# Layer 2's first modulation third computed inside layer 1's feed-forward part, and the norms shared by two engines

### Which function is being tuned?

```python
mod = silu(c) @ w_ada[l] + b_ada[l]                 # w_ada[l]: 2048 x 12288
sh_a, sc_a, g_a, sh_f, sc_f, g_f = split(mod, 6)
h = rmsnorm(x, ng[0]) * (1 + sc_a) + sh_a
proj = h @ w_in[l]                                  # 2048 x 5024
...                                                 # attention, convolution, RWKV scan, side by side
x = x + g_a * rmsnorm(concat @ w_out[l], ng[1])
h = rmsnorm(x, ng[2]) * (1 + sc_f) + sh_f
ff = (silu(h @ w_gate[l]) * (h @ w_up[l])) @ w_down[l]   # inner width 5632
x = x + g_f * rmsnorm(ff, ng[3])
```

### What does the change do?

1. Layer 2's stage 0 no longer multiplies. Its 64 ada chunks are loaded and multiplied in blocks 1 to 8 of layer 1's feed-forward part, one behind every three chunks there, a tile per block (`ada_in`, `place`). They accumulate in bank 6; DVE copies the bank at the block's end, and `turn_rows` into bank 7 stands behind chunk 15 of the next block.
2. The down products use banks 0 and 1 in place of 6 and 7, in both layers, with waits for the gate's reading of them (`ff_g`) and for their own adds (`dn_out`).
3. Layer 2's 22 parameter DMAs are issued by ACT behind layer 1's second norm, ahead of its feed-forward part; DVE clears `prm` there.
4. In each of the four norms ACT applies scale and shift to the second sequence's pieces, DVE to the first's; DVE still writes both low parts.
5. The loop over layers is written out in Python on every engine, and layer 1's feed-forward loop too. Buffers `xs` and `tf` serve all norms.

```diff
+        def ada_in(l, j):
+            return l + 1 < LAYERS and 1 <= j <= ADA_EARLY
+        def place(l, j, i):
+            if i >= FFN_CHUNKS:
+                j, i = j + 1, i - FFN_CHUNKS
+            return ffn_base(l, j) * 4 + i + (i // 3 if ada_in(l, j) else 0)
...
-            with sp.Fori(0, LAYERS) as l:
+            for l in range(LAYERS):
...
-                with sp.Fori(0, 8) as i:
-                    load_tile(ql + Q_ADA01 + i * 2, wada, i * NW)
+                if l == 0:
+                    with sp.Fori(0, 8) as i:
+                        load_tile(ql + Q_ADA01 + i * 2, wada, i * NW)
...
+                    for j in range(1, FF_TILES):
+                        for i in range(FFN_CHUNKS):
...
+                            load(0, place(l, j, i), src)
+                            if ada_in(l, j) and i % 3 == 2:
+                                a = i // 3
+                                load(0, place(l, j, i) + 1, wnext[:, 2 * a:2 * a + 2, (j - 1) * NW:j * NW])
...
-            def norm(it, tf):
+            def norm(it, tf, sh):
+                act.wait_ge(nt_m, it + 1)
                 for b in range(8):
                     g, kq = b % 2, b // 2
-                    act.wait_ge(nt_f, it * 8 + (b + 1))
+                    if g == 0:
+                        act.wait_ge(nt_T, it * 8 + (b + 2))
+                        if kq:
+                            act.wait_ge(nt_lo, it * 8 + b)
+                        for j in range(4):
+                            k = 4 * kq + j
+                            e = act.activation(tf[:, 1, j * P:(j + 1) * P], bank[5 + b % 4][:, j * P:(j + 1) * P], ACT.Identity,
+                                               bias=modT[:, sh, k, 1:2], scale=modT[:, sh + 1, k, 1:2])
+                        e.then_inc(nt_fa, 1)
+                        act.wait_ge(nt_f, it * 4 + (kq + 1))
+                    else:
+                        act.wait_ge(nt_fa, it * 4 + (kq + 1))
                     act.activation(actH[:, 4 * kq:4 * kq + 4, g * P:(g + 1) * P],
...
-                squares(xs1, x)
-                parameters(l)
+                squares(xs, x)
+                if l == 0:
+                    parameters(l)
...
+                norm(l * 2 + 1, tf, 3)
+                if l + 1 < LAYERS:
+                    parameters(l + 1)
                 ffn(l)
...
                     if b >= 4:
-                        pe.wait_ge(nt_f, it * 8 + (b - 3))
+                        pe.wait_ge((nt_f, nt_fa)[g], it * 4 + (kq - 1))
...
+                def block_with_ada(j):
+                    for i in range(FFN_CHUNKS):
+                        at = place(l, j, i)
+                        if i == 0:
+                            pe.wait_ge(ff_g, l * FF_TILES + j)
+                            pe.wait_ge(dn_out, l * (4 * FF_TILES) + j * 4 - 1)
+                        if i == CPT:
+                            pe.wait_ge(dn_out, l * (4 * FF_TILES) + j * 4)
+                            turn(j - 1)
...
+                        pe.wait_ge(lo_ready, (sl + S_FFN - 2 + 6 * j) * 4 + (i + 1))
...
+                        e.then_inc(chunk_used, 1)
+                        if i % 3 == 2 and ada_in(l, j):
+                            if i == 2:
+                                pe.wait_ge(rows_out, 2 + 8 + (j - 1))
+                            ada_chunks(0, at + 1, at + 2, 6, 2 * (i // 3))
+                        if i == 2 * CPT - 1 and ada_in(l, j - 1):
+                            turn_rows(rows1[:, 0], 7).then_inc(ada_post, 1)
...
-                for b in range(8):
-                    g, kq = b % 2, b // 2
+                for b in range(0, 8, 2):
+                    kq = b // 2
                     dve.wait_ge(nt_T, it * 8 + (b + 1))
...
-                        e = TS(tf[:, b % 2, j * P:(j + 1) * P], bank[4 + b % 4][:, j * P:(j + 1) * P],
-                               modT[:, sh + 1, k, g:g + 1], modT[:, sh, k, g:g + 1], ALU.mult, ALU.add)
+                        e = TS(tf[:, 0, j * P:(j + 1) * P], bank[4 + b % 4][:, j * P:(j + 1) * P],
+                               modT[:, sh + 1, k, 0:1], modT[:, sh, k, 0:1], ALU.mult, ALU.add)
                     e.then_inc(nt_f, 1)
-                    if b:
-                        low(b - 1)
-                low(7)
+                    low(b)
+                    low(b + 1)
...
+                        e = TT(out, out, bank[(0 if n % 2 == 0 else 4) + g][:], ALU.add)
...
-                norm(l * 2 + 1, tf2, 3, 2)
+                norm(l * 2 + 1, tf, 3, 2)
+                if l + 1 < LAYERS:
+                    dve.memset(prm[:, 0], 0.0).then_inc(prm_zero, 1)
                 ffn(l)
```

More of the change, by code:

```diff
@@ L81 @@
 COLS = COL_B + 6 * KT
-VSTEPS, FSTEPS = 70, 27
+VSTEPS, FSTEPS = 68, 27
 BARS = 7
@@ L581, in turned, with high @@
                                        bank[4 + g][:].rearrange("p (k t) -> p k t", k=4), ACT.Copy).then_inc(ff_hi, 1)
+                def high(j, i0, i1):
+                    for i in range(i0, i1):
+                        at = place(l, j, i)
+                        before = place(l, j, i - LEAD) if i >= LEAD else at - LEAD
+                        act.wait_ge(raw_full[at % SLOTS], 16 * (at // SLOTS + 1))
+                        act.wait_ge(chunk_used, before + 1 + SLOTS)
+                        act.activation(hiW[:, i % LEAD], rawW[:, at % SLOTS], ACT.Copy).then_inc(hi_ready, 1)
                 hi(ql + Q_FFN, 4, 12)
                 gate(ql + Q_FFN, 0)
[L585 to L593, removed]
+                hi(ql + Q_FFN + 2, 4, 12 if not ada_in(l, 1) else 8)
+                if l + 1 < LAYERS:
+                    high(1, 0, 4)
+                    for j in range(1, FF_TILES):
+                        high(j, 4, 12)
+                        act.wait_ge(ff_u, l * FF_TILES + j)
+                        act.wait_ge(chunk_used, place(l, j, CPT - 1) + 1 + SLOTS)
+                        for g in range(2):
+                            act.activation(sg[:, g], bank[g][:], ACT.Sigmoid).then_inc(ff_s, 1)
+                        turned(j - 1)
+                        high(j, 12, 28)
+                else:
+                    with act.Fori(1, FF_TILES) as j:
+                        qb = act.snap(ql + (Q_FFN - 2) + j * 6)
+                        hi(qb, 4, 12)
+                        act.wait_ge(ff_u, l * FF_TILES + j)
+                        gate(qb, j)
+                        turned(j - 1)
+                        hi(qb + 2, 4, 12)
+                        hi(qb + 4, 4, 12)
                 turned(FF_TILES - 1)
-                hi(ql + (Q_FFN + 4 + 6 * (FF_TILES - 1)), 4, 8)
+                hi(ffn_base(l, FF_TILES - 1) + 6, 4, 8)
             act.wait_ge(c_in, 32)
@@ L675, in _ @@
             pool.memset(s0bd[:], 0.0).then_inc(rw_s0, 1)
-            with pool.Fori(0, LAYERS) as l:
+            for l in range(LAYERS):
                 pool.wait_ge(sq_in, l * 8 + 2)
@@ L1111, in turn, with products @@
                         e.then_inc(ff_T, 1)
+                def products(out, H, L, i, slot, first, last):
+                    mm(out, H, hiW[:, i[0] % LEAD, i[1]], first, False)
+                    mm(out, H, loW[:, slot, i[1]], False, False)
+                    return mm(out, L, hiW[:, i[0] % LEAD, i[1]], False, last)
                 def down(s, j):
@@ L1151, in _ @@
             pe.wait_ge(cs_done, 5)
-            with pe.Fori(0, LAYERS) as l:
-                ql = pe.snap(l * Q_LAYER)
-                with pe.Fori(0, 4) as i:
-                    ada(pe.snap(ql + Q_ADA01 + i * 4), pe.snap(l * 8 + i * 2))
+            for l in range(LAYERS):
+                ql = kept(pe, l * Q_LAYER)
+                if l == 0:
+                    with pe.Fori(0, 4) as i:
+                        ada(kept(pe, ql + Q_ADA01 + i * 4), kept(pe, l * 8 + i * 2))
                 pe.wait_ge(par_rows, l * (13 * 16) + 13 * 16)
```

229 lines of the change are left out of this document (151 added, 78 removed).

### Where does the old version spend its time?

One profiled execution on the slowest core, in us unless ns is written; L12 is line 12 of the kernel. 1 busy time (PEld: TensorE's weight loads), 2 busy tenths in 40 slices (PEclk: granted clock), 3 DMA queues, 4 the chain that ended last, 5 costly groups with the idle time before them and its releaser, 6 DMA issues.

```text
span 3153.0 us, 48841 instructions
## 1 busy us (share of the span) xinstructions
PE 2871.3 (91%) x17315; PEld 2176.1 (69%) x17315; DVE 1646.6 (52%) x2172; ACT 1094.0 (35%) x1377; POOL 165.9 (5%) x209
## 2 busy tenths in 40 slices
PE   6899788889899999999878997888898999999997
PEld 1578555567688888888615785555677888888885
DVE  0466545444655555555515655555356555555554
ACT  0244322224344444444203443222234444444442
POOL 1000111110000000000010001111000000000000
PEclk9999988889899999999989998888898999999998
DMA  9765666645366666666496655666454666666662
GB/s 363 240 181 157 199 205 215 215 149 186 114 187 187 190 188 187 189 190 186 140 319 218 176 162 177 216 216 216 162 160 137 187 190 187 188 190 187 186 190 90
DMA packets 317241, 600.57 MB, mean 190 GB/s; under 512 B 23184, under 2 KB 29288, under 8 KB 316584
## 3 DMA queue, kind: packets, MB, share of 16 engines
q1 hardware_dynamic: 309488, 592.90, 59.3%
q10 hardware_dynamic: 7608, 5.60, 0.6%
HBM read 595.28 MB, written 3.15 MB: 190 GB/s over the span
## 4 chain that ended last, share of the span: by engine, by line
PE 76%; issue 10%; DVE 6%; DMA 5%; ACT 1%; POOL 1%; DVEq 1%; SPq 0%; ACTq 0%; POOLq 0%
PE bank L758 74%; DMA rawW<-in_w_ada 5%; PE bank L1110 1%; DVE xs L1291 1%; DVE AE L1495 0%; DVE ksq L1469 0%; DVEq L286 0%; SPq L335 0%; DVE BF L1495 0%; DVE tf L1272 0%; POOL qst L667 0%; DVE cs L1453 0%; DMA out_new_v<-proj 0%; PE bank L1042 0%; DVE x L1293 0%
## 5 line engine op out<-in xcount | busy, mean ns | idle before, releaser
L1219 DVE TENSOR_TENSOR loW<-rawW,hiW 128x1024 fp32r<-128x1024 f32 x592 | 724.9, 1226 | 737.0 <-ACT hiW L376 736.6
L376 ACT ACTIVATE hiW<-rawW 128x1024 fp32r<-128x1024 f32 x592 | 627.1, 1061 | 962.6 <-PE bank L758 960.6
L758 PE MATMUL bank<-hiW,actH 128*128 128x512 f32 (+1 forms) x2304 | 901.0, 391 | 18.3 <-DVE loW L1219 15.8
L758 PE MATMUL bank<-loW,actH 128*128 128x512 f32 (+1 forms) x2304 | 893.8, 388 | 0.0
L758 PE MATMUL bank<-hiW,actL 128*128 128x512 f32 (+1 forms) x2304 | 893.6, 388 | 0.0
L758 PEld LDWEIGHTS bank<-hiW,actH 128*128 128x128 f32 x2304 | 435.9, 189 | 109.0 <-DVE loW L1219 16.0
L758 PEld LDWEIGHTS bank<-hiW,actL 128*128 128x128 f32 x2304 | 435.3, 189 | 89.1
L758 PEld LDWEIGHTS bank<-loW,actH 128*128 128x128 f32 x2304 | 435.8, 189 | 87.8 <-issue 1.0
L758 PE MATMUL bank<-rawW,csR 128*32 128x512 f32 x1536 | 321.6, 684 | 107.5 <-DMA rawW<-in_w_ada 51.5
L758 PE MATMUL bank<-hiW,ffH 128*128 128x512 f32 x704 | 281.5, 400 | 3.2 <-DVE ffL L1589 3.2
L758 PE MATMUL bank<-hiW,ffL 128*128 128x512 f32 x704 | 280.9, 399 | 0.0
(11 more groups left out here) (246 smaller groups left out, 2264.4 us busy)
## 6 DMA issues: line engine op xcount, KB each, us to landing
rawW<-in_w_ada SPq DMA_DIRECT2D x384, 512.0 KB, 7.9
rawW<-in_w_gate SPq DMA_DIRECT2D x176, 512.0 KB, 3.7
rawW<-in_w_up SPq DMA_DIRECT2D x176, 512.0 KB, 3.7
rawW<-in_w_down SPq DMA_DIRECT2D x176, 512.0 KB, 3.6
rawW<-in_w_in SPq DMA_DIRECT2D x144, 512.0 KB, 3.6
rawW<-in_w_out SPq DMA_DIRECT2D x64, 512.0 KB, 3.6
rawW<-in_w_in SPq DMA_DIRECT2D x16, 160.0 KB, 2.3
x<-in_x_prompt SPq DMA_DIRECT2D x1, 1024.0 KB, 8.3
```

The source lines that it names most:

```text
L376: act.activation(hiW[:, c % LEAD, :, 0:width], rawW[:, c % SLOTS, :, 0:width], ACT.Copy).then_inc(hi_ready, 1)
L758: return pe.matmul(out, a, b, start=start, stop=stop, skip_group_check=True)
L1219: TT(loW[:, slot, :, 0:width], rawW[:, slot, :, 0:width], hiW[:, c % LEAD, :, 0:width].bitcast(F32), ALU.subtract).then_inc(lo_ready, 1)
```

### What were the times without the change?

| | |
|---|---|
| median of 3 runs | 3153.46 us (3147.15 to 3154.85) |
| the profiled execution | 3154.8 us, its span 3153.0 us |
| PE busy | 2871.3 us (91%) |
| DVE, ACT, POOL busy | 52%, 35%, 5% |
| layer 2's stage 0 on the PE | from 1583.9 to 1674.5 us of the span |
| a feed-forward block | 66.9 us, 10 in each layer |

### What happened to the run time?

Run time stayed within half a per cent, up by 0.45%.

The changed kernel takes 3165.96 us (median of 6 runs, 3163.59 to 3171.58), the kernel before, beside it, 3152.43 us (6 runs, 3147.15 to 3154.85): 1.0045 times as long, 95% interval 1.0034 to 1.0056. It is slower by some 0.4%. The forecast was 3158 us, with 3142 to 3171 as the range. The two profiled executions lie 8.8 us apart (spans 3161.8 and 3153.0 us), and what follows splits these 8.8 us. The profiled one is the fastest of the changed kernel's six runs and the slowest of the other's; so 5 us of the 13.5 between the medians lie in the spread of the runs, and no trace here splits them.

A forecast was written before the change was run, and what follows sets the result against it. The PE bounds feed-forward blocks, loads bound layer 2's stage 0. Terms -79.7 - 3.9 + 74.2 + 7.0 + 7.1 = +4.7 us took the profiled 3154.8 to 3159.5; forecast 3158 us, range 3142 to 3171.

The forecast's parts named there:

- layer 2's stage 0: Start of layer 2: of 96.5 us only 16.8 stay, with POOL's scaling as longest step; 79.7 us go.
- 64 ada chunks: Layer 1's feed-forward blocks: each chunk adds 1.16 us to a PE without idle time, 74.2 us in all.
- eight turnings: Layer 1's feed-forward blocks: eight turns of a tile, each costing 0.87 us like eight transposes, add 7.0 us.
- layer 1's feed-forward entry with its norm: ACT's 22 DMA issues make the fifth chunk 4.8 us late, half clock behind adds 2.3: together 7.1 us.
- three other norms, to the first product or turn: Norms shared by ACT and DVE: first product after 6.3 us in place of 7.6; three norms win 3.9 us.
- The drain rival: Feed-forward blocks: each switch between 128 and 32 columns empties the PE, 1.31 us a chunk, 3168 us; chance 0.20.
- Weights fetched ahead: Feed-forward blocks: PE loads weights of chunk and next matmul under running matmuls, 0.88 us a chunk, 3140 us; chance 0.20.
- ACT's issues cost nothing: Layer 1's feed-forward entry: issues at half the time or enough chunks in hand, -1.3 for 7.1, 3150 us; chance 0.15.
- The step that failed: RWKV stage: no term in the sum, so its passes were taken as unchanged, at 0 us.
- other engines and loads in the blocks: Layer 1's feed-forward blocks: more loads, DVE's bank copy and new waits put at nothing; 8 to 10 us if waits showed.

The follow-up runs named there:

- four-strip chunks: Changed kernel with the PE's RWKV loop written out, each lone ada chunk as four 256-column matmuls in four strips: 3102.36 us against 3130.15.

### Why was the prediction right, and where it was not?

The range held and the sum was close: +4.7 forecast, +8.8 between the profiled executions. In the medians it is 13.5 us, past the prediction's own mark of 3163 us for "slower", to which it gave a chance of 0.30, for other reasons. That the sum came within 4 us is in part luck: misses of both signs cancel. Term by term, from starts of the same instructions in both traces:

| term | forecast | measured |
|---|---|---|
| layer 2's stage 0 | -79.7 | -79.8 |
| layer 1's feed-forward end, with its residual | 0 | -0.8 |
| 64 ada chunks | +74.2 | +76.9 |
| eight turnings | +7.0 | +7.0 |
| layer 1's feed-forward entry with its norm | +7.1 | +7.1 |
| three other norms, to the first product or turn | -3.9 | -5.0 |
| layer 2's projection, behind its norm | 0 | -1.5 |
| RWKV passes, layer 1 and layer 2 | 0 | +10.3, -3.5 |
| start and end | 0 | -1.9 |

- *Stage 0.* As forecast, with POOL's scaling as its bound: 16.7 us for 16.8. The experiment with DVE's scaling shows that this bound is a choice.
- *The chunk.* 1.20 us for 1.16: 0.09 ahead, 0.99, 0.10 behind, and 0.02 not placed. The number was right and one reason half seen. The prediction said that a single chunk does not get the 0.43 of chunks in a run; that this is because it fills two of four strips was not in it, and was what a better version needed. The drain rival falls at its price: it began at 1.24, and the four-strip chunks cost 0.79 with the same two changes of shape. A smaller drain is not excluded. The Trainium skill, "TensorEngine Tiling (Array Packing)", section Tiling Modes, says that a change of mode drains the TensorE. The traces leave for that at most the 0.35 us or so at a chunk's edges. Weights fetched ahead falls too: the matmul behind a chunk is followed only after 0.33 to 0.34 at all 48 chunks of blocks 2 to 7.
- *The entry.* The issues take 9.3 us for 9.0, the fifth chunk starts 26.2 us behind the norm's first factor for 25.3, the PE stands 7.4 us for 6, and the clock is down behind it. Spreading the issues gives 10.3 back, and "ACT's issues cost nothing" falls.
- *The norms.* At layer 2's first norm 6.31 us pass from the first factor (1700.36) to the first product (1706.67), as forecast; ahead of the two feed-forward parts it is 6.78, half a microsecond more. What was left out is what the earlier start spares behind it. The six microseconds from layer 2's first product have a granted clock of 0.90, where they had 0.73, and 26 matmuls in them for 22, which at 0.23 is 0.9 us of work. Before, then after:

```profile
1690.00:1696.00 6.00, 6.00 (x22) 4.82 (x21) 5.73 (x15) 1.88 (x3) 0.00 (x0) 0.73 0.06 7
1707.00:1713.00 6.00, 6.00 (x26) 4.86 (x25) 4.25 (x12) 4.84 (x12) 0.00 (x0) 0.90 0.22 55
```

Taken back in the experiment, the norms cost 7 to 10 us.

- *The step that failed* is one that the sum doesn't have: the RWKV stage stands in it at nothing, without a reason. The prediction asked for other engines and loads in the blocks only, and priced one jump, ACT's at the head of the layer loop, without looking for others. The PE's loop there jumps back over a body whose start is no longer at hand, 4.2 to 4.9 us a jump before. Writing out the layer loop gave each layer its own body, at another place in the code (argued from the program; no address was read). With the loop written out in both kernels the passes differ by -1.7 us in place of the net +6.8, which is the 8.5 us by which the spans come together. The net of +6.8 us is more than the 4.1 us that the sum missed; the norms and the start gave part of it back. That jumps cost was to be seen beforehand in the chain of waits, as "issue" at each head. The Trainium skill, "Runtime: NRT & Kernel Launch", section Instruction fetch mechanics, names such a stall. Which way the cost would move was not to be worked out from these.

What stays open: how a place in the code turns into the second gap (a packet shows that instructions come in it, not which); why layer 2's passes won 3.5 us, and why the passes of the two kernels freed of the jump still differ by 2 to 4 us a layer; and the 5 us between the medians' difference and the spans'.

### What carries over to other kernels?

Look for "issue" at the heads of hardware loops on the path that sets the end: there an engine may wait for its own instructions, and any edit elsewhere that moves its code can move that wait, so compare two versions with such loops written out. Work slipped into a full matmul stream costs what it occupies of the array, not what it needs: two 32-row strips took the time of four, so put narrow matmuls side by side in groups. DMA issues in an in-order queue are work of that engine; put them where it has slack.

### What was not expected of the hardware?

- A jump of the PE's queue over the RWKV body (some 850 matmul records and as many weight loads a pass) left 4.0 to 5.3 us without a matmul. The feed-forward loop, with some 300 of each a block, jumps without a gap: the PE is busy for 66.93 of 66.93 us in a block of layer 2 before. From 2500 to 3050 us of that loop the DMA view has no instruction packet at all, while one RWKV pass (451.71 to 531.10) has nine of 16 KB.
- The half clock behind such gaps adds to them, and the work of ACT and DVE, late by 1.6 us each in their place, takes from what is won: taking six jumps away gave 36 us in the changed kernel, 6 a jump, and 24 to 27 in the kernel before, 4 to 4.5 a jump.
- The time of an ada chunk's waves does not depend on how many of the four strips it uses: 0.43 us for four records, 0.45 for two.
